# Rotary half-swap in the retention mixer: four DMAs against a TensorE product

### What is the reference?

```python
def rotary(x, pos):                      # x: (B,S,H,64)
    x1, x2 = xf[..., :half], xf[..., half:]
    return concatenate([x1*cos - x2*sin, x2*cos + x1*sin], -1)

def retention(q, k, v, g, norm_g):
    q, k = rotary(q, pos) * 64**-0.5, rotary(k, pos)
    scores = einsum('bnthd,bnshd->bnhts', qc, kc) * d_intra
    y_intra = einsum('bnhts,bnshe->bnthe', scores, vc)
    kv = einsum('bnshd,bnshe->nbhde', kc * k_dec, vc)
    # state = state * chunk_dec + kv; y_cross = (qc * q_dec) @ state
    y = head_norm(y_intra + y_cross)
    return silu(g) * y
```

### What does the change do?

The swap of halves is no longer made by DMA into two SBUF buffers. TensorE multiplies the raw q or k by a signed permutation into PSUM banks 3 and 4 (q) or 5 and 6 (k), and VectorE multiplies those banks by the (now unsigned) sine and adds them, in halves of 512. These products stand at the head of each round and wait until the banks are free. GpSimd's first splitting of a layer's retention stage reaches only to k0 before the clears and the rope tables, where it reached g0.

```diff
-            def exchange(r, m):
-                if r:
-                    sp.wait_ge(sem["re_roped"], 2 * (r - 1) + m + 1)
-                sp.wait_ge(sem["re_raw_ready"], 2 * r + m + 1)
-                for q in range(0, P, 32):
-                    o = q ^ 32
-                    sp.dma_start(re_swap[m][q:q + 32, :], re_raw[m][o:o + 32, :]).then_inc(sem[f"re_swapped{m}"], 16)
...
-                    for m in range(2):
-                        if i >= SKEW2 + 2 and IN2[i - 4][0] == "qk"[m]:
-                            exchange(4 * l + int(IN2[i - 4][1]), m)
                     load_through(INDEX[("in2", l, i, 0)])
-                exchange(4 * l + 3, 0)
-                load_through(INDEX["out2", l, 0, 0])
-                exchange(4 * l + 3, 1)
...
+                def rotate2(r, m):
+                    pe.wait_ge(sem["re_raw_ready"], 2 * r + m + 1)
+                    for ci in range(2):
+                        last = mm(psum[3 + 2 * m + ci][:, :], k("rot"), re_raw[m][:, ci * 512:(ci + 1) * 512], start=True, stop=True)
+                    last.then_inc(sem["re_rot"], 1)
...
                 for j in range(4):
                     r = 4 * l + j
+                    if r:
+                        pe.wait_ge(sem["re_am"], 2 * r)
+                    rotate2(r, 0)
+                    if r:
+                        pe.wait_ge(sem["re_cent"], 2 * r)
+                        pe.wait_ge(sem["re_sd"], 2 * r)
+                    rotate2(r, 1)
                     part(f"v{j}", 0)
                     part(f"v{j}", 1)
                     part(f"g{j}", 0)
                     pe.wait_ge(sem["re_vt"], r + 1)
-                    if r:
-                        pe.wait_ge(sem["re_am"], 2 * r)
+                    pe.wait_ge(sem["re_roped"], 2 * r + 1)
                     turn2(3, re_raw[0], "re_vt_turned")
                     pe.wait_ge(sem["re_roped"], 2 * r + 2)
-                    if r:
-                        pe.wait_ge(sem["re_cent"], 2 * r)
-                        pe.wait_ge(sem["re_sd"], 2 * r)
                     turn2(5, re_k, "re_kt")
...
-                    act.wait_ge(sem["re_swapped0"], 64 * (r + 1))
+                    act.wait_ge(sem["re_rot"], 2 * r + 1)
                     act.wait_ge(sem["re_cos"], 2 * r + 1)
                     take(f"v{j}", 0, re_raw[0])
...
-                        act.wait_ge(sem["re_swapped1"], 64 * (r + 1))
+                        act.wait_ge(sem["re_rot"], 2 * r + 2)
                         act.wait_ge(sem["re_cos"], 2 * r + 2)
                         take(f"k{j + 1}", 0, re_raw[1])
...
                     for m, dst in enumerate((re_q, re_k)):
-                        dve.wait_ge(sem[f"re_swapped{m}"], 64 * (r + 1))
-                        link(V.tensor_tensor(re_swap[m], re_swap[m], re_cs[:, S:2 * S], ALU.mult))
+                        dve.wait_ge(sem["re_rot"], 2 * r + m + 1)
                         dve.wait_ge(sem["re_cos"], 2 * r + m + 1)
-                        link(V.tensor_tensor(dst, dst, re_swap[m], ALU.add))
+                        for ci in range(2):
+                            sl = slice(ci * 512, (ci + 1) * 512)
+                            b = psum[3 + 2 * m + ci][:, :]
+                            link(V.tensor_tensor(b, b, re_cs[:, S + ci * 512:S + (ci + 1) * 512], ALU.mult))
+                            link(V.tensor_tensor(dst[:, sl], dst[:, sl], b, ALU.add))
                         dve.sem_inc(sem["re_roped"], 1)
...
             for l in layers:
-                split_through(in2_index(l, "g0"))
+                split_through(in2_index(l, "k0", 1))
                 pool.wait_ge(sem["po_mixed"], 2 * (l + 1))
                 pool.wait_ge(sem["sg_mixed"], 2 * (l + 1))
                 link(G.memset(re_kz[0][HD:P, :], 0.0))
```

More of the change, by code:

```diff
@@ L172, in rope_tables @@
     ang2 = np.concatenate([ang2] * 4, 1).T
-    sign = np.where(np.arange(P) % HD < HD // 2, f32(-1), f32(1))[:, None]
     return [np.ascontiguousarray(x, dtype=f32) for x in
-            (np.concatenate([np.cos(ang), np.sin(ang)], 1), np.concatenate([np.cos(ang2), np.sin(ang2) * sign], 1))]
+            (np.concatenate([np.cos(ang), np.sin(ang)], 1), np.concatenate([np.cos(ang2), np.sin(ang2)], 1))]
 CONST_AT, CONSTS = masks()
@@ L337, in two_mixers @@
     re_sq, re_rs = a.take(512), a.take(512)
-    re_swap = [nt[:, m * S:(m + 1) * S] for m in range(2)]
     assert a.at <= n2 - 2 * S
@@ L365, in two_mixers @@
         m_tables sg_ready sg_turned sg_col_ready sg_vz_ready sg_sum sg_mixed po_in po_ready po_sum po_mixed
-        re_clear re_cs_in re_raw_ready re_swapped0 re_swapped1 re_cos re_roped re_vt re_vt_turned re_v_in re_kt re_kd_ready re_kz_ready
+        re_clear re_cs_in re_raw_ready re_rot re_cos re_roped re_vt re_vt_turned re_v_in re_kt re_kd_ready re_kz_ready
         re_usum re_states re_scores re_am re_ysum re_ycopied re_mean re_cent re_sq_ready re_var re_sd re_mixed
```

### What did one profiled run look like?

One profiled execution on the slowest core, in us unless ns is written; L12 is line 12 of the kernel. 1 busy time (PEld: TensorE's weight loads), 2 busy tenths in 40 slices (PEclk: granted clock), 3 DMA queues, 4 the chain that ended last, 5 costly groups with the idle time before them and its releaser, 6 DMA issues.

```text
span 3931.0 us, 47680 instructions
## 1 busy us (share of the span) xinstructions
PE 3582.2 (91%) x19164; PEld 2875.7 (73%) x19164; DVE 1977.3 (50%) x2489; ACT 944.8 (24%) x1528; POOL 1657.7 (42%) x1025
## 2 busy tenths in 40 slices
PE   5998787999878789898999999998899799999998
PEld 3785576777557667786788888877687678888886
DVE  5674524559452546332474554466423275544556
ACT  3113433321243323222221111113222221111111
POOL 2224643454374355432643333335533363333334
PEclk9998998999899899999999999999999899999999
DMA  5510000231000033211321111114211231111112
GB/s 197 220 33 6 1 29 23 89 131 54 16 1 29 23 137 114 66 54 33 123 65 54 49 38 54 53 36 131 81 54 54 73 104 49 38 53 50 49 42 93
DMA packets 87021, 255.43 MB, mean 65 GB/s; under 512 B 9744, under 2 KB 12816, under 8 KB 86032
## 3 DMA queue, kind: packets, MB, share of 16 engines
q1 hardware_dynamic: 81456, 238.74, 19.3%
q10 hardware_dynamic: 5344, 13.63, 1.0%
HBM read 227.17 MB, written 16.78 MB: 62 GB/s over the span
## 4 chain that ended last, share of the span: by engine, by line
PE 75%; DVE 16%; POOL 3%; ACT 2%; issue 2%; DMA 2%; SPq 0%; DVEq 0%; ACTq 0%; POOLq 0%
PE banks L680 21%; PE banks L681 20%; PE banks L682 20%; DVE wk L1881 3%; DVE wk L1935 2%; PE banks L796 2%; PE banks L824 2%; DVE nt L1786 2%; DVE h_lo L1802 1%; POOL nt L2391 1%; DVE nt L1775 1%; PE banks L652 1%; DVE wk L2037 1%; PE banks L653 1%; PE banks L654 1%
## 5 line engine op out<-in xcount | busy, mean ns | idle before, releaser
L680 PE MATMUL banks<-h_hi,w_hi 128*128 128x512 f32 (+1 forms) x3504 | 1366.5, 390 | 24.4 <-POOLq L2352 21.5
L681 PE MATMUL banks<-h_lo,w_hi 128*128 128x512 f32 (+1 forms) x3504 | 1347.5, 385 | 0.0
L682 PE MATMUL banks<-h_hi,w_lo 128*128 128x512 f32 (+1 forms) x3504 | 1341.2, 383 | 0.0
L2350 POOL CAST w_hi<-raw 128x1024 fp32r<-128x1024 f32 (+2 forms) x386 | 405.6, 1051 | 1912.8 <-PE banks L682 1549.5
L2351 POOL TENSOR_TENSOR w_lo<-raw,w_hi 128x1024 fp32r<-128x1024 f32 (+2 forms) x386 | 855.0, 2215 | 30.9
L680 PEld LDWEIGHTS banks<-h_hi,w_hi 128*128 128x128 f32 x3504 | 662.6, 189 | 172.7 <-POOLq L2352 26.3
L681 PEld LDWEIGHTS banks<-h_lo,w_hi 128*128 128x128 f32 x3504 | 663.0, 189 | 134.9 <-issue 7.7
L682 PEld LDWEIGHTS banks<-h_hi,w_lo 128*128 128x128 f32 x3504 | 661.9, 189 | 136.0
L680 PE MATMUL banks<-g_hi,w_hi 128*128 128x512 f32 x704 | 278.2, 395 | 9.9 <-DVEq L2289 8.4
L2300 DVE TENSOR_SCALAR nt<-wk,v 128x1024 f32<-128x1024 f32 x88 | 87.4, 994 | 391.6 <-ACTq L1718 373.6
L1523 ACT ACTIVATE wk<-banks 128x512 f32<-128x512 f32 x200 | 119.1, 595 | 679.1 <-PE banks L682 657.1
(11 more groups left out here) (235 smaller groups left out, 3890.1 us busy)
## 6 DMA issues: line engine op xcount, KB each, us to landing
raw<-w_in SPq DMA_DIRECT2D x114, 512.0 KB, 3.6
raw<-w_ffn SPq DMA_DIRECT2D x96, 512.0 KB, 3.5
raw<-w_out SPq DMA_DIRECT2D x64, 512.0 KB, 3.8
raw<-w_down SPq DMA_DIRECT2D x96, 256.0 KB, 2.6
x<-w_mod SPq DMA_DIRECT2D x16, 1024.0 KB, 6.7
wk<-residual SPq DMA_DIRECT2D x48, 256.0 KB, 2.6
gw<-w_mod SPq DMA_DIRECT2D x4, 2048.0 KB, 20.5
residual<-x ACTq DMA_DIRECT2D x4, 2048.0 KB, 10.4
```

The lines of the kernel that those rows point to most:

```text
L680: mm(o, wh[:, ws], hi[:, at_, t0:t0 + n], start=kt == 0, stop=False)
L681: mm(o, wh[:, ws], lo[:, at_, t0:t0 + n], start=False, stop=False)
L682: last = mm(o, wl[:, ws], hi[:, at_, t0:t0 + n], start=False, stop=kt == nk - 1)
L2350: link(G.tensor_copy(w_hi[:, sl], raw[:, sl]))
```

### How long did it take before?

| what | before |
|---|---|
| median of 3 runs | 3940.74 us (3932.82 to 3941.93) |
| profiled execution | 3932.82 us, span 3931.0 us |
| TensorE busy | 3582.2 us, 91% of the span |
| VectorE, ScalarE, GpSimd busy | 50%, 24%, 42% |
| the chain that ended last | TensorE 75%, VectorE 16%, GpSimd 3%, ScalarE 2% |
| the swap DMAs (nt<-wk) | x64, 128 KB each, median 2.3 us to landing |
| the rope tables (wk<-rope) | x2, 1024 KB each, median 5.1 us to landing |

### Faster or slower?

Slower: a run takes 0.53% more time than it did.

The changed kernel took 3957.39 us (median of 5 runs, 3954.68 to 3961.88) against 3940.74 us (5 runs, 3932.82 to 3941.93): 16.65 us more. By the medians the ratio is 1.0042; the estimate over the runs is 1.0053 with a 95% interval of 1.0042 to 1.0065, which on 3940.74 us is 20.9 us (16.6 to 25.6). The profiled execution took 3962.25 us.

A forecast was written before the change was run, and what follows sets the result against it. TensorE was taken to set the end; 20.7 us of products and 6 of idle in six later rounds, plus 6 lost in the first rounds, made 33 us over 3940.74: 3974 us, range 3955 to 3988.

The forecast's parts named there:

- the price of the products: Each round's four added fp32 128x512 products on TensorE, 0.86 us apart: 3.45 us a round, 27.6 over eight.
- 1 us of idle in each later round: Six later rounds: second pair of rotations waits for the previous round's inverse deviation, about 1 us idle each, 6 in all.
- the waits at the transposes of the first rounds: First round of each layer: TensorE's waits of 2.1 and 3.6 us for late ropes would go, 5.7 us saved.
- The step that failed: First round of each layer: v0 8.6 us later, 5.7 us idle and some slow-clock time saved, about 3 us net loss.
- some slow clock: First round of each layer: slow-clock time behind the 5.7 us of idle would be saved too; no separate size given.
- the forecast's way to a tie: First rounds give back 8 us each if v0's split is in time and weight loads are freed; near 3941 us at best.

### Why was the prediction right on the direction and too high on the size?

**The main cause.** The kernel is slower because it now pays on TensorE, the engine that sets the end, for a swap that DMAs had made behind TensorE's other work. Each of the six later rounds of heads (three in each of two layers) has four fp32 products of 128x512 more, one starting 0.86 us after another, and about 1 us of new idle: 64.4 us against 59.8, 27.7 us over the six; the first round of each layer gives 6.2 of it back. With the second pair of rotations issued three times, four more products, a round grew by another 3.4 to 3.5 us; with the second pair put behind the round's first v projection it fell to 63.3, so the idle is 1.1 us of the 4.6 and the products are 3.5. The Trainium skill, "FP8 and Floating Point Precision", section TensorE Precision Notes, says that a true fp32 product goes through the array in four passes; the trace comes near it, with 0.86 us beside the 0.229 us at which the split projections' products follow one another, 3.8 times.

**What was right.** The forecast said slower, 3974 us in 3955 to 3988, from the price of the products (3.45 us in a round) and 1 us of idle in each later round for the inverse deviation of the round before (0.96 measured). For the six later rounds that made 20.7 + 6 = 26.7 us, and 27.7 was measured. That the waits at the transposes of the first rounds (5.7 us) would go was right too, but they went with the order of GpSimd and not with the swap DMAs: they are gone as well in the kernel before with the new order alone, which keeps the DMAs. The measured total, 3957.39 us, lies only 2.4 us above the lower end of the range, so that the range held was in part luck: the forecast rise in time was 33 us, the timed one 16.65 (16.6 to 25.6 by the interval), the account of the two stages from the traces 21.5.

**The step that failed.** It was the first round of each layer. The forecast let v0, the first projection there, start 8.6 us later, since its weights' split now stands behind the clears and the rope tables, set 5.7 us of lost waits at the transposes and some slow clock against it, and made it a net loss of 3 us in each layer. Measured from the transposes of the gating branch that open the round, v0 started 4.2 us later in the first layer (43.3 us behind them, 39.1 before) and 4.0 in the second, and the round was 2.6 and 3.7 us shorter, 6.2 in all. Against the forecast's loss of 6 that is 12 us, the whole gap between 33 and 21.5. Some 9 of the 12 are v0's start; the rest is what was saved behind it, 6.8 and 7.7 us where the forecast had 5.7 and in effect nothing for the slow clock.

What the forecast left out is where v0's split had been before: it ran under VectorE's pool windows, the adds that the pool mixer's products wait for, with 1.04 us of cast and 3.21 of subtraction inside the 7.82 us of four adds. TensorE waited for VectorE there, 4.15 us, and the pool mixer's products behind that idle ran at a granted clock of 0.66 in that stretch. That is a mix of its two levels, 1.2 and 2.4 GHz. With the split moved the adds take 4.99 us, the wait is 1.32 us and the clock stays at 1.00 in these 10 us; it falls in the next 10, to 0.72, behind the 5.97 us of wait for the split. The window of the kernel before (length; busy time of PE, PEld, DVE, ACT and POOL; granted clock, DMA share, GB/s):

```profile
1600.00:1610.00 10.00, 6.62 (x9) 2.10 (x9) 0.38 (x1) 2.53 (x4) 0.00 (x0) 0.66 0.00 0
```

and the same window of the changed kernel:

```profile
1600.00:1610.00 10.00, 6.61 (x15) 2.62 (x16) 0.38 (x1) 2.53 (x4) 2.58 (x3) 1.00 0.15 52
```

So the pool mixer hands TensorE over 5.4 and 4.3 us earlier, and half of the 8.6 us was gone before the wait for the split began; from there to v0's start it took 9.7 and 8.3 us, about as forecast.

The earlier start makes up most of the miss, but it is not by itself a gain. With v0's split alone put back ahead of the clears, the changed kernel's first rounds were 4.0 and 0.0 us shorter, so moving it cost as much in waiting as it freed, or more. The order also moved g0's split. Before, that split waited until its weights had landed and held back the clears and the cosine products, so that the transposes of v and k came behind 2.14 and 3.59 us of idle and the clock fell once more (0.66 from 1630 to 1640 us). With g0's split moved and v0's left, the kernel's first rounds were 6.5 and 3.7 us shorter than before, the rotations included. No run moves g0's split and nothing else, so its share is not measured apart.

The order alone, put into the kernel before with the DMAs kept, made its first rounds 3.1 and 2.9 us shorter: as much as the changed kernel's first rounds gained. TensorE was idle no less there (12.9 us in the first layer, 12.7 before); it was busy for 55.7 us in place of 59.0 with the same products, at a granted clock of 0.93 in place of 0.90. The rotations of the first rounds cost nothing that can be told from the differences between executions, since they stand in the wait for the split: in the kernel with the order alone that idle is 10.16 us, with the rotations 5.97, with the second pair issued three times 2.92.

The Trainium skill, "SBUF — State Buffer", section Who interferes with whom, says that a VectorE instruction with two inputs in SBUF contends with a GpSimd instruction that reads SBUF. The Trainium skill, on the same page, section Summary: rules for kernel authors, adds that the second one to issue is held until the first has finished. The trace agrees: the adds have two SBUF inputs, and the one that started 1.03 us into a subtraction of 3.21 us ended 1.08 us behind it, after 3.255 us beside 1.21 for an undisturbed add; VectorE's product in the gating branch took 1.99 in place of 0.69 us in the kernel whose split ran under it.

**What stays open.** With v0's split put back ahead of the clears the changed kernel took the same time within the intervals (1.0058 of the kernel before, 1.0041 to 1.0074, against 1.0053). With v0 split after the pool windows but ahead of the wait for the tables the first rounds were 11.9 us shorter than in the changed kernel, yet its times spread over 24 us and show no gain. There the forecast's way to a tie, 8 us given back by each first round if v0's split is in time, came about in the trace (9.4 and 8.8 us against the kernel before), and the kernel still took 1.0063 of the time before (1.0041 to 1.0086). The profiled spans differ by 8 us more than the two stages do; 2.8 of that arose ahead of the first of them and 4.9 behind the last round's states' products, where the granted clock over 160 us was 0.89 after and 0.93 before. Whether the change has a part in that was not shown.

### What carries over to other kernels?

Here, moving data by TensorE in place of a DMA cost its full length in the rounds where TensorE had no gap, and nothing that could be told where TensorE waited anyhow; so price each place by the wait that ends last there, round by round. When a change also reorders an engine that is off the path, ask what each piece of its work had been lying on before, and what had been queued behind it: here one split that moved had been stretching the adds that TensorE waited for, another had been holding back the products that TensorE's transposes waited for, and a round that was forecast to lose 3 us gained 3. Idle time is half of the account: with the order alone TensorE waited as long as before, and the round was shorter by what the granted clock gave back.

### What was not expected of the hardware?

The pace of TensorE's products is not the same in all executions, at a full granted clock. Over a window of 200 us in the last layer's feed-forward, without a wait, the profiled execution of the kernel before made 875 products, 0.2286 us each:

```profile
3400.00:3600.00 200.00, 200.00 (x875) 164.11 (x874) 99.16 (x80) 24.87 (x33) 72.11 (x54) 1.00 0.17 49
```

and the profiled execution of the kernel with the second pair three times over 858, 0.2331 us each:

```profile
3400.00:3600.00 200.00, 200.00 (x858) 161.97 (x857) 100.38 (x72) 30.26 (x41) 68.31 (x44) 1.00 0.15 45
```

By these two paces the last 700 us of it were some 14 us slower, an estimate, in a part of the program that no edit touched; from the last round's states' products to the end it took 907.7 us, the changed kernel 899.3 and the kernel before 894.5. What sets the pace was not found; differences of this size between executions are why the rounds above are read from traces and not from totals.
